# Moving eight of twelve adaLN modulation chunks into the input-projection loop

**Profile.** How to read it: one execution, slowest core, us unless ns; L and a number is a source line. 1 busy time by engine, 2 the same in 40 slices (tenths; PEclk the granted TensorE clock), 3 DMA queues, 4 the chain that set the end, 5 groups by cost and what they waited for, 6 DMA issues and landing times.

```text
span 1706.7 us, 22543 instructions; the slowest of 8 cores (1684.7 to 1706.7 us)
## 1 busy us (share of the span) xinstructions
PE 1287.7 (75%) x6850; PEld 678.5 (40%) x6930; DVE 545.1 (32%) x921; ACT 434.9 (25%) x850; POOL 185.6 (11%) x188
## 2 busy tenths in 40 slices
PE   2470499999977763677777772774999995999993
PEld 1150344444422552455555551332444432444431
DVE  1020622333310048544444441663212014112014
ACT  0004322222220134244443441563111012111012
POOL 4100011000000000222221220000111110111110
PEclk9655599999999875555555555896999998999997
DMA  8938732222127300000000003224556347557343
GB/s 139 153 56 222 239 31 26 20 20 20 8 78 212 112 1 1 1 1 1 1 1 1 1 2 74 86 75 62 74 75 90 47 63 160 75 75 91 46 64 109
DMA packets 119874, 111.48 MB, mean 65 GB/s; under 512 B 32456, under 2 KB 101320, under 8 KB 119754
## 3 DMA queue, kind: packets, MB, share of 16 engines
q0 software_dynamic: 95168, 55.11, 25.8%
q1 hardware_dynamic: 24588, 54.93, 10.3%
HBM read 156.73 MB, written 8.39 MB: 97 GB/s over the span
## 4 chain that ended last, share of the span: by engine, by line
PE 64%; DVE 11%; DMA 11%; issue 6%; ACT 5%; POOL 1%; DVEq 1%; SPq 0%; ACTq 0%; POOLq 0%
PE ps L564 10%; PE ps L1097 9%; PE ps L1102 9%; PE ps L1119 9%; PE ps L602 5%; DMA arena<-w_ada 5%; PE ps L848 3%; PE ps L844 3%; DMA arena<-dfts 2%; PE ps L851 2%; PE ps L997 2%; DVE arena L868 2%; DVE arena L812 2%; DMA arena<-x 2%; PE ps L875 1%
## 5 line engine op out<-in xcount | busy, mean ns | idle before, releaser
L1097 PE MATMUL ps<-arena 128*128 128x512 bf16 x690 | 168.3, 385 | 27.9 <-ACT arena L1106 13.3
L564 PE MATMUL ps<-arena 128*128 128x512 bf16 (+3 forms) x832 | 182.7, 366 | 1.8 <-ACT arena L580 0.4
L1102 PE MATMUL ps<-arena 128*128 128x512 bf16 x690 | 165.9, 381 | 4.4 <-DVE arena L1137 3.6
L1119 PE MATMUL ps<-arena 128*128 128x512 bf16 x690 | 159.5, 387 | 6.7 <-DVE arena L1130 5.3
L1107 DVE TENSOR_TENSOR arena<-arena,ps 128x512 bf16<-128x512 bf16 x88 | 60.4, 687 | 253.6 <-PE ps L1102 235.5
L564 PEld LDWEIGHTS ps<-arena 128*128 128x128 bf16 (+1 forms) x856 | 83.5, 98 | 91.6 <-issue 4.6
L1106 ACT ACTIVATE arena<-ps 128x512 bf16<-128x512 f32 x88 | 52.4, 597 | 242.4 <-PE ps L1097 239.2
L1097 PEld LDWEIGHTS ps<-arena 128*128 128x128 bf16 x704 | 69.2, 99 | 112.7 <-issue 31.9
L1119 PEld LDWEIGHTS ps<-arena 128*128 128x128 bf16 x704 | 69.5, 99 | 96.3 <-issue 18.0
L1102 PEld LDWEIGHTS ps<-arena 128*128 128x128 bf16 x704 | 69.1, 98 | 88.5 <-issue 6.9
L875 PE MATMUL ps<-arena 128*128 128x64 bf16 x384 | 43.7, 237 | 72.2 <-DVE arena L868 72.2
(11 more groups left out here) (170 smaller groups left out, 1686.2 us busy)
## 6 DMA issues: line engine op xcount, KB each, us to landing
arena<-x SPq DMA_DIRECT2D x48, 512.0 KB, 4.8
arena<-w_ada POOLq DMA_DIRECT2D x12, 1024.0 KB, 29.6
arena<-w_gate POOLq DMA_DIRECT2D x22, 512.0 KB, 5.8
arena<-w_up POOLq DMA_DIRECT2D x22, 512.0 KB, 7.7
arena<-w_down POOLq DMA_DIRECT2D x44, 256.0 KB, 4.3
arena<-dftc SPq DMA_DIRECT2D x32, 256.0 KB, 4.2
arena<-dfts SPq DMA_DIRECT2D x32, 256.0 KB, 4.5
out<-arena SPq DMA_DIRECT2D x16, 512.0 KB, 2.7
```

What stands on the lines that cost most here:

```text
L564: S.add('pe', lambda e, k=k, pa=pa, sl=sl, wc=wc, ntok=ntok, rhs_of=rhs_of: e.matmul(PB(pa)[0:wc, 0:ntok], lhsT=wst[sl][:, k, 0:wc], rhs=r ...
L1097: S.add('pe', lambda e, k=k, sl=sl, gb=gb, tok0=tok0, fi=fi: e.matmul(PB(gb), lhsT=wgs[sl][:, k, fi * 128:(fi + 1) * 128], rhs=h2T[:, k, t ...
L1102: S.add('pe', lambda e, k=k, sl=sl, ub=ub, tok0=tok0, fi=fi: e.matmul(PB(ub), lhsT=wus[sl][:, k, fi * 128:(fi + 1) * 128], rhs=h2T[:, k, t ...
L1119: S.add('pe', lambda e, fc=fc, sl=sl, t=t, fi=fi: e.matmul(PB(t), lhsT=hT[:, fc, t * 128:(t + 1) * 128], rhs=wds[sl][:, fi, :], start=(fc ...
```

**Old kernel.**

| what | value |
| --- | --- |
| measured times | 1708.06 and 1734.74 us (median 1721.4) |
| the profiled execution's own time | 1708.22 us |
| its span on the slowest core | 1706.7 us (cores: 1684.7 to 1706.7) |
| busy TensorE, VectorE, ScalarE, GpSimd | 75%, 32%, 25%, 11% of the span |
| chain that ended last | TensorE 64%, VectorE 11%, DMA 11% (w_ada 5%) |
| mean granted TensorE clock | 0.787 on that core |

**Task.**

```python
# D_MODEL 1024, SEQ 2048, CTX_LEN 256, N_MOD 6, DEPTH 1, D_FF 2816
mx = (silu(c) @ w_ada + b_ada)                      # 6 vectors of 1024
sm_x, cm_x, gm_x, sf_x, cf_x, gf_x = split(mx, 6)
mc = silu(c_ctx) @ w_ada + b_ada
sm_c, cm_c, ... = split(mc, 6)
hc = modulate(rms_norm(ctx, g_pre_mix), sm_c, cm_c)
hx = modulate(rms_norm(x, g_pre_mix), sm_x, cm_x)
p  = hx @ w_in ; conv_rows and silu on part of it ; (the same for hc)
y  = bidirectional SSD scan + xs * d_skip
x  = x + gm_x * rms_norm(concat(fourier_mix(u), rms_norm(y * silu(z))) @ w_out, g_post_mix)
h2 = modulate(rms_norm(x, g_pre_ffn), sf_x, cf_x)
x  = x + gf_x * rms_norm(swiglu(h2), g_post_ffn)
```

**Modification.** Only chunks 0 to 3 of `w_ada` (`sm`, `cm`) and one of the four gains stay in the modulation stage; of its transposing and broadcasting groups those for `sm`, `a_bc_x` and `a_bc_c` stay. `screp` is the silu of `c` repeated over 128 columns, kept in the room of `Dsk`; the building of `Dsk` moves to the start of the scan. Chunks 4 to 11 are fetched and multiplied in the projection loop, in the room of the `xt` tiles: chunk j is issued behind item 2+12j and multiplied behind item 10+12j. With `screp` as the stationary operand the product comes out already broadcast over the partitions; the bias is added and the gain multiplied on VectorE. The two chunks of `sf` are multiplied with the weights as the stationary operand and one moving column. `ada_dma` and `ada_mm` below are new.

```diff
--- before.py
+++ after.py
@@ -329,9 +329,6 @@
               writes=['gssd_col'], dma='gssd_col')
         S.add('sp', lambda e: e.dma_start(out=nA_bc, in_=alog_d.broadcast_to([128, 24])), writes=['nA_bc'], dma='nA_bc')
         S.add('sp', lambda e: e.dma_start(out=dsk_bc, in_=dsk_d.broadcast_to([128, 12])), writes=['dsk_bc'], dma='dsk_bc')
-        for h in range(12):
-            S.add('dve', lambda e, h=h: e.tensor_scalar(out=Dsk[:, h, :], in0=ident, scalar1=dsk_bc[:, h:h + 1], scalar2=None,
-                                                        op0=ALU.mult), reads=['ident', 'dsk_bc'], writes=['Dsk'])
 
         if stage == 0.5:
             dump('a_bc_x', G1, ['Dsk', 'Sel', 'maskF3', 'maskB3', 'triF', 'triB', 'convw_col', 'convb_col', 'dtb_col', 'gssd_col', 'nA_bc'])
@@ -350,7 +347,7 @@
 
         S.add('sp', lambda e: e.dma_start(out=c2t[0:2, :], in_=c2_d), writes=['c2t'], dma='c2t')
         S.add('sp', lambda e: e.dma_start(out=bada2[0:2, :], in_=bada_d.broadcast_to([2, 6 * D])), writes=['bada2'], dma='bada2')
-        for gi, gd in enumerate([gpm_d, gqm_d, gpf_d, gqf_d]):
+        for gi, gd in enumerate([gpm_d]):
             S.add('sp', lambda e, gi=gi, gd=gd: e.dma_start(out=gains[gi], in_=gd.broadcast_to([128, D])),
                   writes=[('gain', gi)], dma=('gain', gi))
         S.add('pool', lambda e: e.memset(sel0[0:2, :], 1.0), writes=['sel0'])
@@ -369,12 +366,14 @@
                   reads=['sc32', 'ident32'], writes=[('ps', 7)])
         S.add('dve', lambda e: e.tensor_copy(out=scT.rearrange("p a b -> p (a b)"), in_=PB(7)[:, 0:16]),
               reads=[('ps', 7)], writes=['scT'])
+        screp = Dsk[:, 0:8, :]
+        S.add('dve', lambda e: e.tensor_copy(out=screp, in_=scT[:, :, 0:1].to_broadcast([128, 8, 128])), reads=['scT'], writes=['Dsk'])
         if stage == 0.7:
             dump('a_bc_x', G1, ['scT', 'sel0', 'sel1', 'nA_bc'])
             finalize()
             return nc
         wada_v = wada_d.rearrange("(k p) n -> p k n", p=128)
-        for t in range(12):
+        for t in range(4):
             sl = t % 5
             S.add('pool', lambda e, t=t, sl=sl: e.dma_start(out=wa[sl], in_=wada_v[:, :, t * 512:(t + 1) * 512]),
                   writes=[('wa', sl)], dma=('wa', sl))
@@ -388,14 +387,14 @@
                   reads=[('ps', pb), 'bada2'], writes=[('mrow', t)])
 
         if stage == 0.8:
-            dump('a_bc_x', mrow[:, 0:1024], [('mrow', t) for t in range(12)])
+            dump('a_bc_x', mrow[:, 0:1024], [('mrow', t) for t in range(4)])
             finalize()
             return nc
 
         def mrow_keys(v):
             return [('mrow', 2 * v), ('mrow', 2 * v + 1)]
 
-        for v, dst in ((0, smcol), (3, sfcol)):
+        for v, dst in ((0, smcol),):
             for j in range(8):
                 S.add('pe', lambda e, v=v, j=j: e.matmul(PB(7)[:, 2 * j:2 * j + 2],
                                                          lhsT=mrow[0:2, v * D + j * 128:v * D + (j + 1) * 128],
@@ -403,8 +402,7 @@
                       reads=mrow_keys(v) + ['ident32'], writes=[('ps', 7)])
             S.add('dve', lambda e, dst=dst: e.tensor_copy(out=dst.rearrange("p a b -> p (a b)"), in_=PB(7)[:, 0:16]),
                   reads=[('ps', 7)], writes=[('col', v)])
-        bl = [(1, sel0, a_bc_x, 0, True, 'a_bc_x'), (1, sel1, a_bc_c, 0, True, 'a_bc_c'), (4, sel0, a2_bc, 2, True, 'a2_bc'),
-              (2, sel0, G1, 1, False, 'G1'), (5, sel0, G2, 3, False, 'G2')]
+        bl = [(1, sel0, a_bc_x, 0, True, 'a_bc_x'), (1, sel1, a_bc_c, 0, True, 'a_bc_c')]
         for bi, (v, selt, dst, gi, plus1, key) in enumerate(bl):
             pbs = (4, 5) if bi % 2 == 0 else (2, 3)
             for hh in range(2):
@@ -422,7 +420,6 @@
                         out=dst[:, hh * 512:(hh + 1) * 512], in0=PB(pbs[hh]), in1=gains[gi][:, hh * 512:(hh + 1) * 512],
                         op=ALU.mult), reads=[('ps', pbs[hh]), ('gain', gi)], writes=[key])
         dump('a_bc_x', a_bc_x, ['a_bc_x'])
-        dump('G1', G1, ['G1'])
 
         if stage == 1:
             finalize()
@@ -446,8 +443,11 @@
         xbcc = M.alloc([14, CT], BF16)
         dtr = M.alloc([T + CT], F32)
         mark_c = M.top
+        off_xt = M.top
         xt = [M.alloc([D], F32) for _ in range(4)]
+        off_xs = M.top
         xs = [M.alloc([D], BF16) for _ in range(2)]
+        off_xs_end = M.top
         wst = [M.alloc([8, 128], BF16) for _ in range(3)]
         dg = [M.alloc([7, 128], BF16) for _ in range(2)]
         padl = [M.alloc([8, 70], BF16) for _ in range(2)]
@@ -613,12 +613,72 @@
                     out=dtr[0:24, d0:d0 + ntok], in_=PB(pa)[0:24, 0:ntok], func=AF.Identity, bias=dtb_col[0:24, :]),
                       reads=[('ps', pa), 'dtb_col'], writes=[('dtr', gidx)])
 
+        MW = Mem(arena, off_xs, base=off_xt)
+        wa2 = [MW.alloc([8, 512], BF16) for _ in range(2)]
+        MB = Mem(arena, off_xs_end, base=off_xs)
+        btile = MB.alloc([512], F32)
+        gtile = MB.alloc([512], F32)
+        ada_dst = {2: (G1, gqm_d, False, 'G1'), 4: (a2_bc, gpf_d, True, 'a2_bc'), 5: (G2, gqf_d, False, 'G2')}
+
+        def ada_dma(j):
+            t = 4 + j
+            sl = j % 2
+            S.add('pool', lambda e, t=t, sl=sl: e.dma_start(out=wa2[sl], in_=wada_v[:, :, t * 512:(t + 1) * 512]),
+                  writes=[('xt', 2 * sl), ('xt', 2 * sl + 1), ('wa2', sl)], dma=('wa2', sl))
+
+        def ada_mm(j):
+            t = 4 + j
+            v, half = t // 2, t % 2
+            sl = j % 2
+            bk = 4 + j % 2
+            if v == 3:
+                S.add('sp', lambda e, t=t: e.dma_start(out=btile[:, 0:4], in_=bada_d[0:1, t * 512:(t + 1) * 512].rearrange(
+                    "o (j p) -> p (o j)", p=128), allow_slow_non_contiguous=True), writes=[('xs', 0), 'btile'], dma='btile')
+                for n4 in range(4):
+                    for k in range(8):
+                        S.add('pe', lambda e, n4=n4, k=k, sl=sl, bk=bk: e.matmul(
+                            PB(bk)[:, n4:n4 + 1], lhsT=wa2[sl][:, k, n4 * 128:(n4 + 1) * 128], rhs=screp[:, k, 0:1],
+                            start=(k == 0), stop=(k == 7)), reads=[('wa2', sl)], writes=[('ps', bk)])
+                S.add('dve', lambda e, half=half, bk=bk: e.tensor_tensor(out=sfcol[:, half * 4:(half + 1) * 4, 0], in0=PB(bk)[:, 0:4],
+                                                                         in1=btile[:, 0:4], op=ALU.add),
+                      reads=[('ps', bk), 'btile'], writes=[('sfcol', half)])
+                return
+            dst, gain_d, plus1, key = ada_dst[v]
+            S.add('sp', lambda e, t=t: e.dma_start(out=btile, in_=bada_d[0:1, t * 512:(t + 1) * 512].broadcast_to([128, 512])),
+                  writes=[('xs', 0), 'btile'], dma='btile')
+            S.add('sp', lambda e, half=half, gain_d=gain_d: e.dma_start(
+                out=gtile, in_=gain_d[0:1, half * 512:(half + 1) * 512].broadcast_to([128, 512])),
+                  writes=[('xs', 1), 'gtile'], dma='gtile')
+            for k in range(8):
+                S.add('pe', lambda e, k=k, sl=sl, bk=bk: e.matmul(PB(bk), lhsT=screp[:, k, :], rhs=wa2[sl][:, k, :],
+                                                                  start=(k == 0), stop=(k == 7)),
+                      reads=[('wa2', sl)], writes=[('ps', bk)])
+            dh = dst[:, half * 512:(half + 1) * 512]
+            if plus1:
+                S.add('dve', lambda e, dh=dh, bk=bk: e.scalar_tensor_tensor(out=dh, in0=PB(bk), scalar=1.0, in1=btile,
+                                                                           op0=ALU.add, op1=ALU.add),
+                      reads=[('ps', bk), 'btile'], writes=[(key, half)])
+            else:
+                S.add('dve', lambda e, dh=dh, bk=bk: e.tensor_tensor(out=dh, in0=PB(bk), in1=btile, op=ALU.add),
+                      reads=[('ps', bk), 'btile'], writes=[(key, half)])
+            S.add('dve', lambda e, dh=dh: e.tensor_tensor(out=dh, in0=dh, in1=gtile, op=ALU.mult),
+                  reads=[(key, half), 'gtile'], writes=[(key, half)])
+
+        ada_at = {}
+        if cmax == 23:
+            for j in range(8):
+                ada_at[2 + 12 * j] = ('dma', j)
+                ada_at[2 + 12 * j + 8] = ('mm', j)
         if items:
             c_mm(0)
         for n in range(len(items)):
             if n + 1 < len(items):
                 c_mm(n + 1)
             c_post(n)
+            if n in ada_at:
+                kind, j = ada_at[n]
+                (ada_dma if kind == 'dma' else ada_mm)(j)
+        dump('G1', G1, [('G1', 0), ('G1', 1)])
         dump('uT', uT[:, 0, 0:512], [('uT', 0, 1)])
         dump('zcm', zcm[:, 0, 0:512], [('zcm', 0, 1)])
         dump('xbc', xbcX[:, 0, 0:512], [('xbc', 0, 0)])
@@ -779,6 +839,9 @@
         rstdy = MF4.alloc([16], F32)
         TR, SC, EF, EB, Y0, Y1, ST0 = 0, 1, 2, 3, 4, 5, 6
         hv = lambda t: t.rearrange("p (h d) -> p h d", h=12)
+        for h in range(12):
```

(4 more changed lines are left out.)

**Forecast.** Everything was taken to wait for the modulation stage, and TensorE to limit the projection loop. Terms -70 + 10.5 + 6.3 + 3 + 3 + 2 = -45 us took 1708 us to 1663 us, between 1645 and 1688 us 8 times in 10.

**After the run.** The edit saved 2.2% of the run time.

The changed kernel takes 1672.25 us in the median (11 runs), the kernel before 1713.31 us (10 runs, 1706.91 us the lowest). The ratio is 0.9784 with a 95% interval of 0.9757 to 0.981: on 1708 us that is 37 us less, between 32 and 42 us. The profiled execution of after took 1678.6 us, that of before 1708.2 us. The ratio leaves out the executions that were over 1.5% longer than the fastest of their kernel (1734.74, 1748.79 and 1756.6 us before, 1750.28 us after), which the medians take in, so it is not the quotient of the medians. Its interval reaches to 0.981: that the kernel became faster is clear, that it did so by more than 2% is likely and not certain.

The account below looks back on a forecast made before the run.

Parts of the forecast that it names:

- The main cause: Modulation stage, which everything waits for: four w_ada chunks for twelve end its last product at 48 us, 57 us less.
- barrier earlier: End of modulation stage: fewer products (57 us), one transposing group (3.5 us) and three broadcasts (10 us) less, some 70 us earlier.
- six chunks as 48 wide products: Projection loop, TensorE: six deferred chunks of eight 512-column products, 1.75 us a chunk, add 10.5 us.
- two chunks as 64 one-column products: Projection loop, TensorE: two transposed chunks, 64 single-column products paced by a 98 ns weight load, add 6.3 us.
- VectorE ahead of the cast: Projection loop: two VectorE operations per chunk, 0.7 us each, ahead of the cast feeding the convolution, perhaps 3 us in all.
- second w_in tile late: Projection loop: the second w_in tile, queued behind the first deferred chunk, may come 3 us late.
- diagonal matrices at the scan's start: Start of the scan: building the diagonal matrices there costs 2 us.
- The strongest way to a slower kernel: Projection loop: weight tiles queue behind each chunk, TensorE waits 6 us eight times; gain given back, about 1711 us.

**Why the prediction came out 9 us too low, and where it was right.**

**The main cause: right.** The forecast was that the kernel gets faster since everything behind the modulation stage waits for it, and that the barrier falls 70 us earlier with four chunks of w_ada for twelve. The fetch of ctx was issued at 61.4 us instead of 132.35 us, 71 us earlier. With that cut, the diagonal matrices at the start of the scan and none of the eight chunks done anywhere, the kernel took 0.9618 of before: 65 us less. With the chunks done in the projection loop it took 0.9784, 37 us less. The chunks cost the loop 29 us, in which it was TensorE that set the pace.

**The time.** Forecast were 1663 us (1645 to 1688), measured 1672.25 us, inside the range. The gain was forecast at 45 us, and is 37 us by the ratio. In us, as means of the cores where stages are meant:

| term | forecast | measured |
| --- | --- | --- |
| barrier earlier | -70 | -71 |
| six chunks as 48 wide products | +10.5 | +10.4 (6 x 1.73) |
| two chunks as 64 one-column products | +6.3 | +1.6 (2 x 0.80) |
| VectorE ahead of the cast | +3 | +9.8 |
| second w_in tile late | +3 | +5.7 |
| diagonal matrices at the scan's start | +2 | +5.1 to +5.7 |

The measured terms sum to -38 us (with 5.4 us for the last). The times of the products are read from start to start; the terms of VectorE and of the late tile are differences between loops of single executions, and two loops of the same instructions differed by 4.0 us (305.2 and 301.2 us), so that each is known to a few microseconds only.

**The step that failed: VectorE's work ahead of the cast.** The prediction gave 3 us in all, without a working, for two operations of 0.7 us that stand behind each wide chunk and ahead of the next cast. Two of the six chunks came where no convolution follows and cost no wait, and three cost 0.8 to 1.2 us. One of the two chunks with one-column products cost 0.6 us. But one product stood where the next column tile begins: there VectorE also built seven diagonals (2.42 us) ahead of the cast, 4.5 us of work in all, and TensorE had only 1.04 us of projection to cover it. VectorE took its operations in the order of its stream: the bias operation waited 5.82 us for the product, and the diagonals, which need nothing of the product, waited behind it. With bias and gain left out the same diagonals were built 3.9 us before the product began, and the convolution did not wait. With bias and gain in place TensorE waited 3.98 us and then made the next convolution at half clock, 3.15 us for 1.69 us. With this one product three items later the waits fell from 7.3 to 4.1 us. With all VectorE operations of the chunks left out, the loop took 295.4 us for 305.2; 7.3 us of waits and 1.4 us of slower convolution are seen in the trace. The prediction had priced these operations as one lump for all places, not what else stands in VectorE's stream at each place and is held up there.

**Mis-sized: the one-column products.** They were priced by the duration of a weight load, 98 ns each. The loads still last 96 ns after the change, but 32 products with their 32 loads passed in 0.80 us, a new load and a new product starting every 25 ns: loads and products overlap, and a duration is not a pace. The Trainium skill, "TensorE: Matmul & The Clock Gate", section "Wait — 56ns, not 53.3ns?", has it that successive matmuls never start closer than about 25 ns however few their columns; the trace agrees (0.80 us by 32). This error of 4.7 us went the other way than the rest and hid part of them, which was luck: with 1.6 us in this term the forecast would have been 1658 us.

**Right in kind, and short by what varies: the late w_in tile.** The wait was seen coming, at 3 us. It was 3.2 to 7.3 us on the eight cores, 4.9 us in the mean, but 1.1 to 4.2 us and 2.5 us in the mean in a kernel with the same loop and the diagonal matrices built elsewhere. The granted clock, 0.84 in the 10 us before, was 0.68 in the 10 us of the wait and back at 0.98 behind it; this part was not in the forecast. With the first chunk issued behind the second and third w_in tile the wait was gone and the loop 2.4 to 6.4 us shorter than in these two. The Trainium skill, "TensorE: Matmul & The Clock Gate", section "What's actually happening", says that the idle array's clock is at 1.2 GHz and goes to 2.4 GHz after sustained work. The trace agrees where the clock fell: it was 0.50, the lower of the two levels, in the convolution of 3.15 us for 1.69 us behind the wait of 3.98 us. In three executions the same wait stood on 24 cores, and on two of them the convolution behind it took its 1.69 us all the same. The 29 us of the loop are not a matter of traffic: with all chunks fetched and none multiplied, the loop took 281.8 us, 5.7 us over the 276.1 us without any of it, 4.3 us of which were waits for the late tiles at its start.

**Mis-sized: the diagonals.** The twelve operations were put at 2 us. Ten of them last 254 ns each, but they start 0.36 us apart, and on the slowest core the first two took 0.86 and 0.62 us; again duration was not pace. They stood at the head of VectorE's stream for 5.2 us, and the first scan product that needs VectorE waited 5.79 us. Built in the Fourier stage instead, the stretch ahead of that product went from 62.0 to 56.9 us (56.3 before), and the Fourier stage took 89.4 us for 91.0.

**The strongest way to a slower kernel** was that weight tiles queue behind every chunk and TensorE waits eight times. It waited once. Chunks landed 12.2 to 17.3 us after their issue, and w_in tiles in 7.6 us in the median for 4.2 before, but from the second chunk on both had been issued early enough: no core shows a wait for a weight tile there.

**What the traces leave open.** The two profiled executions differ by 30 us and not 37: the Fourier stage of after took 4.5 us more than before and the scan 2.6 us more. The Fourier stage took 91.5 us also without any deferred work, and 87.0 us in another kernel with all of the products, so it varies from one execution to the next. TensorE waits there mostly for the matrices of the transform (`cs`, `dftc`, `dfts`), 16.9 us before and 20.1 us after in the mean of the cores; why the waits vary was not tried. All seven executions with the earlier barrier lie above the 86.5 us of the one before, so a small part may belong to the change. The waits for w_in vary in the same way, and why is open too.

**What to carry to other kernels.**

TensorE work that is moved out of a serial prologue into a loop that TensorE fills is not hidden. What is gained is the difference between the two places: here 71 us of transfers and slow small products became 29 us in the loop, 12 us of products and the rest waits and the lower clock behind them. The transfers themselves were hidden but for one late tile. Where such work is put in, look at each place of insertion in the streams of all engines: what follows it on VectorE and is held up while VectorE waits for the inserted product, how wide the next product is that has to cover it, and which small transfer now queues behind a large one. Constants built at the head of a stage cost here their full 5 us on the chain; the same operations in a stage where that engine is mostly idle cost nothing that could be seen.

**What the runs showed of the hardware that was not expected.**

- 32 one-column products, each with a weight load of 96 ns, passed in 0.80 us, 25 ns from start to start.
- A wait of 4 us in a full loop mostly costs more than itself: on 22 of 24 cores the next seven products took 2.1 to 3.15 us, on two the usual 1.69 us.
- Eight 1 MB transfers in the loop, with w_in landing in 7.6 us instead of 4.2 us, took nothing from a loop that fetches ahead, save for the late tile at its start.
- Twelve VectorE operations of 254 ns started 0.36 us apart behind the first two, which took 0.86 and 0.62 us on the slowest core.
